# The first attention head's weights: loaded in the projection's stage or at attention's start

## The edit

The last two of the twelve "working rows" of 1024 elements are cut from `g.scratch` and become a buffer of their own, `g.tail`, which lives through attention. The projection uses it for its turned tiles, for `cos` and `sin` and for one row buffer, `mrows[1]`, which takes its first 512 elements. `g.wq` and `g.wkv` are views of the rest of it, and attention uses them in place of buffers of its own. SyncE loads head 0's weights at the end of its queue in the projection's stage, behind the use of `cos` and `sin`. The waits for the stores of `so` and of the modulation's rows leave the end of GpSimd's stream in the projection; attention's SyncE waits for them before its first load of `sm`, and its VectorE before its first maximum. Their semaphores, and `wt_in`, now outlive the projection's stage.

```diff
@@ class TurnedRows @@
-        self.y = scratch[:, NT * D:(NT + 2) * D].rearrange("p (j k n) -> p j k n", j=2, k=KD)
+        self.y = tail.rearrange("p (j k n) -> p j k n", j=2, k=KD)
@@ project_first @@
-        mrows = [g.scratch[:, n * BANK:(n + 1) * BANK] for n in (9, 2 * NT)]
+        mrows = [g.scratch[:, 9 * BANK:10 * BANK], g.tail[:, 0:BANK]]
...
-        cos, sin = (g.scratch[:, (NT + n) * D:(NT + n + 1) * D] for n in range(2))
+        cos, sin = (g.tail[:, n * D:(n + 1) * D] for n in range(2))
...
-        row_out = [ph.sem(f"row_out{j}") for j in range(2)]
+        so_out, row_out = g.so_out, g.row_out
...
                         if u + QUARTERS < N_QUARTERS:
                             quarter_in(u + QUARTERS)
+                sp.wait_ge(kpe_ready, 1)
+                head_weights(sp, g, 0)
...
-                for sem, n in ((s1_out, 16 * KD), (so_out, 16 * KD), (x_out, 32 * KD), *((r, 16 * len(MOD_BLOCKS)) for r in row_out)):
+                for sem, n in ((s1_out, 16 * KD), (x_out, 32 * KD)):
                     pool.wait_ge(sem, n)
@@ new function @@
+def head_weights(sp, g, head):
+
+    q_cols = g.io["w_uq"].rearrange("(k p) n -> p k n", p=P)
+    kv_cols = g.io["w_ukv"].rearrange("(k p) n -> p k n", p=P)
+    mine = QK if head % 2 == 0 else NOPE
+    sp.dma_start(g.wq[:, :, 0:mine], q_cols[:, :, ds(head * QK, mine)]).then_inc(g.wt_in, 16)
+    if head % 2 == 0:
+        sp.dma_start(g.wq[:, :, QK:], q_cols[:, :, ds((head + 1) * QK + NOPE, ROPE)]).then_inc(g.wt_in, 16)
+    sp.dma_start(g.wkv, kv_cols[:, :, ds(head * (NOPE + VD), NOPE + VD)]).then_inc(g.wt_in, 16)
@@ attention @@
-        wq = ph.sb("wq", [P, QL, QK + ROPE])
-        wkv = ph.sb("wkv", [P, KL, NOPE + VD])
+        wq, wkv = g.wq, g.wkv
...
-        wt_in = ph.sem("wt_in")
+        wt_in = g.wt_in
+        ph.sems += [g.wt_in, g.so_out, *g.row_out]
...
+        def stores_done(eng):
+
+            eng.wait_ge(g.so_out, 16 * KD)
+            for r in g.row_out:
+                eng.wait_ge(r, 16 * len(MOD_BLOCKS))
...
                         sp.wait_ge(full[b], earlier + 1)
-                    q_cols = io["w_uq"].rearrange("(k p) n -> p k n", p=P)
-                    kv_cols = io["w_ukv"].rearrange("(k p) n -> p k n", p=P)
-                    mine = QK if j == 0 else NOPE
-                    sp.dma_start(wq[:, :, 0:mine], q_cols[:, :, ds(head * QK, mine)]).then_inc(wt_in, 16)
-                    if j == 0:
-                        sp.dma_start(wq[:, :, QK:], q_cols[:, :, ds((head + 1) * QK + NOPE, ROPE)]).then_inc(wt_in, 16)
-                    sp.dma_start(wkv[:], kv_cols[:, :, ds(head * (NOPE + VD), NOPE + VD)]).then_inc(wt_in, 16)
+                        head_weights(sp, g, head)
                     if first:
                         sp.dma_start(cos[:], io["t_cos"]).then_inc(cs_in, 16)
                         sp.dma_start(sin[:], io["t_sin"]).then_inc(cs_in, 16)
+                        stores_done(sp)
...
                     split(head, j)
                     if first:
+                        stores_done(dve)
                         maximum(head, 0)
@@ program @@
-        g.scratch = sb("scratch", [P, (NT + 2) * D], scr, side="right")
+        g.scratch = sb("scratch", [P, NT * D], scr, side="right")
...
+                    g.tail = sb("tail", [P, 2 * D], att)
+                    g.wq = g.tail[:, BANK:BANK + QL * (QK + ROPE)].rearrange("p (k n) -> p k n", k=QL)
+                    g.wkv = g.tail[:, BANK + QL * (QK + ROPE):BANK + QL * (QK + ROPE) + KL * (NOPE + VD)].rearrange(
+                        "p (k n) -> p k n", k=KL)
+                    g.wt_in, g.so_out = nc.alloc_semaphore("wt_in"), nc.alloc_semaphore("so_out")
+                    g.row_out = [nc.alloc_semaphore(f"row_out{j}") for j in range(2)]
```

More of the change, by code:

```diff
@@ L392, with __init__ @@
 class TurnedRows:
-    def __init__(self, nc, g, ph, segments, norm, mod, at_shift, at_scale, scratch, tp, loads):
+    def __init__(self, nc, g, ph, segments, norm, mod, at_shift, at_scale, scratch, tail, tp, loads):
         self.nc, self.g, self.norm, self.mod, self.at_shift, self.at_scale, self.tp = nc, g, norm, mod, at_shift, at_scale, tp
@@ L748, in project_first @@
         norm = TurnedRows(nc, g, ph, [(g.io["ctx"], CT // 2, 1, 0), (g.io["x"], LT // 2, 0, N_CTX)],
-                          g.pa[:, PA_NORM1:PA_NORM1 + KD], g.mod1, 0, KD, g.scratch, tp, loads=False)
+                          g.pa[:, PA_NORM1:PA_NORM1 + KD], g.mod1, 0, KD, g.scratch, g.tail[:], tp, loads=False)
         early = {NT - 2: [(0, 0, 0)], NT - 1: [(0, 1, 0), (1, 0, 0)]}
@@ L754, in project_first @@
         key_split = ph.sem("key_split")
-        row_out = [ph.sem(f"row_out{j}") for j in range(2)]
+        so_out, row_out = g.so_out, g.row_out
         names = ("high", "low", "used", "ex_full", "ex_dve", "ex_act", "cs_in", "zeroed", "sq_taken", "sums_ready",
                  "root_ready", "lat_done", "kpe_ready", "kpe_high", "tap", "conv_done", "xc_done", "gated", "x_out",
-                 "s1_done", "s1_out", "so_out", "so_ready", "bias_in", "bias_used", "quarter", "mod_ready",
+                 "s1_done", "s1_out", "so_ready", "bias_in", "bias_used", "quarter", "mod_ready",
                  "row_ready", "dve_step", "gates_full", "grow_ready", "gt_full", "mul_step")
         (high, low, used, ex_full, ex_dve, ex_act, cs_in, zeroed, sq_taken, sums_ready, root_ready, lat_done,
-         kpe_ready, kpe_high, tap, conv_done, xc_done, gated, x_out, s1_done, s1_out, so_out, so_ready, bias_in, bias_used,
+         kpe_ready, kpe_high, tap, conv_done, xc_done, gated, x_out, s1_done, s1_out, so_ready, bias_in, bias_used,
          quarter, mod_ready, row_ready, dve_step, gates_full, grow_ready, gt_full, mul_step) = (
@@ L2691, in project_in @@
             norm = TurnedRows(nc, g, ph, [(g.xn[0:N_CTX], CT // 2, 1, 0), (g.xn[N_CTX:], LT // 2, 0, N_CTX)], gains,
-                              g.mod2, l * 24, l * 24 + KD, flat, ex, loads=True)
+                              g.mod2, l * 24, l * 24 + KD, flat, flat[:, NT * D:(NT + 2) * D], ex, loads=True)
         else:
```

## The program it belongs to

```python
def first_block(x, c, ctx, ...):
    h_l = modulate(rmsnorm(x, norm1[l]), sh1, sc1)
    h_c = modulate(rmsnorm(ctx, norm1[l]), sh1c, sc1c)
    out_c, out_l = mixer(h_c, h_l, ...)
    ...

def mixer(h_c, h_l, angles, last, w_in, q_norm, w_uq, kv_norm, w_ukv, ...):
    qlat_l, kvlat_l, krope_l, xm_l, z_l, gmla_l, gml_l = jnp.split(h_l @ w_in, splits, axis=-1)
    q_l, k_l, v_l = mla_qkv(qlat_l, kvlat_l, krope_l, q_norm, w_uq, kv_norm, w_ukv, angles)
    y_mla_l = attend(q_l, jnp.concatenate([k_c, k_l], 1), jnp.concatenate([v_c, v_l], 1))
    ...

def mla_qkv(q_lat, kv_lat, k_rope, q_norm, w_uq, kv_norm, w_ukv, angles):
    q = (rmsnorm(q_lat, q_norm) @ w_uq).reshape(B, T, MLA_HEADS, QK_NOPE + QK_ROPE)
    kv = (rmsnorm(kv_lat, kv_norm) @ w_ukv).reshape(B, T, MLA_HEADS, QK_NOPE + V_DIM)
    ...
```

## The kernel as it stood

| Quantity | Value |
|---|---|
| Median of three runs | 3521.19 us |
| Span of the profiled execution | 3521.4 us |
| TensorE busy (PE) | 3213.8 us, 91% |
| VectorE busy (DVE) | 1868.0 us, 53% |
| ScalarE busy (ACT) | 1437.6 us, 41% |
| GpSimd busy (POOL) | 664.9 us, 19% |
| Moved by DMA | 463.37 MB, mean 132 GB/s |

### Its profile

The page is one execution under the profiler, slowest core; times in us unless marked ns, Lnnn a source line. Parts: engine busy times, 40 slices in busy tenths (PEclk is TensorE's granted clock), DMA queues, the critical chain, the costliest instruction groups (busy, mean ns, idle before and its releaser), DMA issues. The chain is left out here.

```text
span 3521.4 us, 43016 instructions
## 1 busy us (share of the span) xinstructions
PE 3213.8 (91%) x17109; PEld 2595.3 (74%) x17109; DVE 1868.0 (53%) x2542; ACT 1437.6 (41%) x2001; POOL 664.9 (19%) x445
## 2 busy tenths in 40 slices
PE   7989998999999799694899999789998997999989
PEld 3867776778778677573787878578887776887867
DVE  4356874444444344646788888543415543153643
ACT  3222222333334244431777777441127534212740
POOL 1200001012111155300455554330000003000000
PEclk7999999999999899896999999899999997999999
DMA  6327555001000132324899999531101134211012
GB/s 200 117 64 238 186 183 166 31 24 44 24 26 24 55 119 63 132 90 167 328 388 378 388 379 383 186 104 49 36 19 35 49 102 168 60 43 41 16 73 84
DMA packets 245425, 463.37 MB, mean 132 GB/s; under 512 B 23648, under 2 KB 135385, under 8 KB 245229
## 3 DMA queue, kind: packets, MB, share of 16 engines
q1 hardware_dynamic: 227368, 401.70, 32.6%
q0 software_dynamic: 15264, 57.70, 4.9%
q10 hardware_dynamic: 2596, 1.20, 0.1%
HBM read 405.34 MB, written 55.22 MB: 131 GB/s over the span
## 5 line engine op out<-in xcount | busy, mean ns | idle before, releaser
L2600 DVE TENSOR_TENSOR exp_wl<-wts_raw,exp_wh 128x2048 fp32r<-128x2048 f32 x144 | 394.4, 2774 | 105.7 <-ACT exp_wh L2560 105.7
L2560 ACT ACTIVATE exp_wh<-wts_raw 128x2048 fp32r<-128x2048 f32 x192 | 368.0, 1919 | 196.0 <-PE exp_gate L2489 64.5
L2780 PE MATMUL pr_ps<-l_h_high,pr_wh 128*128 128x512 f32 (+1 forms) x896 | 335.1, 374 | 0.0
L2781 PE MATMUL pr_ps<-l_h_low,pr_wh 128*128 128x512 f32 (+1 forms) x896 | 329.7, 368 | 0.0
L2782 PE MATMUL pr_ps<-l_h_high,pr_wl 128*128 128x512 f32 (+1 forms) x896 | 329.0, 367 | 0.0
L2459 POOL TENSOR_TENSOR exp_wl<-wts_raw,exp_wh 128x2048 fp32r<-128x2048 f32 x48 | 229.4, 4779 | 265.2 <-ACT exp_wh L2560 265.2
L878 PE MATMUL in_ps<-iw_h_high,in_wh 128*128 128x512 f32 (+1 forms) x696 | 268.7, 386 | 0.0
L879 PE MATMUL in_ps<-iw_h_low,in_wh 128*128 128x512 f32 (+1 forms) x696 | 264.1, 380 | 0.0
L880 PE MATMUL in_ps<-iw_h_high,in_wl 128*128 128x512 f32 (+1 forms) x696 | 263.7, 379 | 0.0
L2954 DVE TENSOR_TENSOR pr_wl<-two_raw,pr_wh 128x512 fp32r<-128x512 f32 x84 | 57.8, 692 | 334.1 <-ACT pr_wh L2860 332.7
L1107 DVE SCALAR_TENSOR_TENSOR g_scratch<-g_scratch,g_c 128x512 f32<-128x512 f32 x240 | 180.5, 780 | 28.6 <-DMA g_scratch<-in_w_mod 13.5
(11 more groups left out here) (522 smaller groups left out, 7177.4 us busy)
## 6 DMA issues: line engine op xcount, KB each, us to landing
wts_raw<-in_w_e_gate SPq DMA_DIRECT2D x64, 1024.0 KB, 9.4
wts_raw<-in_w_e_up SPq DMA_DIRECT2D x64, 1024.0 KB, 9.0
wts_raw<-in_w_e_down SPq DMA_DIRECT2D x64, 1024.0 KB, 7.6
g_scratch<-in_w_mod SPq DMA_DIRECT2D x80, 512.0 KB, 4.6
two_raw<-in_w_in SPq DMA_DIRECT2D x84, 256.0 KB, 3.0
iw_raw<-in_w_in SPq DMA_DIRECT2D x74, 256.0 KB, 4.8
mod_w<-in_w_mod SPq DMA_DIRECT2D x4, 2048.0 KB, 11.7
wo_w<-in_w_out SPq DMA_DIRECT2D x2, 4096.0 KB, 13.2
```

The lines of the kernel that those rows point to most:

```text
L2560: act.activation(wh[:, m % RING], raw[:, m % RAW_RING], ACT.Copy).then_inc(high, 1)
L2600: dve.tensor_tensor(wl[:, m % RING], raw[:, m % RAW_RING], wh[:, m % RING].bitcast(F32), ALU.subtract).then_inc(low, 1)
L2780: nc.tensor.matmul(out, wh[:, slot, k, :], hi, start=h == 0 and k == 0, stop=False)
L2781: nc.tensor.matmul(out, wh[:, slot, k, :], lw, start=False, stop=False)
```

## Expected

TensorE was taken to set the pace, so time saved at the seam before attention reaches the end: 7.3 us of earlier start plus 1.5 us of clock, 8.8 us in all, gives 3512.4 us, between 3508.5 and 3516.5.

## On the chip

New time over old: 0.9972, so close to no change.

In the eight runs of each kernel, the changed kernel took 3507.86 us in the median (3503.65 to 3512.55) and the kernel before 3520.43 us (3515.88 to 3524.91). The ratio is 0.9972 with a 95% interval from 0.9963 to 0.9981, which is 9.9 us of 3520 (6.7 to 13.0). These ratios are not the quotients of the medians, which lie 12.6 and 7.3 us apart; that two ways to compare the same runs differ by more than 2 us shows how coarse the times are for an effect of this size. By the ratios the change makes the kernel faster by something between 5 and 10 us; their mean stands for 7.4 us.

What follows compares the result with a forecast made beforehand.

Steps and rivals of the forecast that it cites:

- What bounds the seam: Between projection and attention: TensorE idles 10.23 us, for the last store's landing and then 5.04 us of weight transfer.
- The crossing: Between projection and attention: all engines step into the next stage, estimated at 1 us; TensorE would start 7.3 us earlier.
- The clock: Attention's start: about six slow weight loads lose 2.6 us after the long pause; 1.5 us counted as won.
- The total: Whole kernel: 8.8 us gained, 3512.4 us, between 3508.5 and 3516.5; faster by over 0.2% given 0.72.
- the two waits: At the seam: the wait for GpSimd's last store and the 5.04 us for the weights; the change takes out both.
- a shift of the later stages: Later matmul stages: moved low-clock stretches cost more than the seam gives, ending near 3530 us; slower was given 0.04.
- The other rival: At the seam: only the load leaves the path, gain 5 us, counted as no difference; within 0.2% was given 0.24.

Runs made afterwards that it cites:

- the second measurement: The changed kernel, unedited, against the kernel before on another chip: medians 3509.38 us in 11 runs and 3516.68 us in 21, ratio 0.9986.

## Review

### Why the prediction was right

**The main cause is the pause of TensorE between projection and attention.** It fell from 10.23 to 3.45 us, 6.8 us, and the two measured gains, 9.9 and 4.9 us, lie on either side of it. With the new buffers alone, the weights loaded late and the stores waited for as before, the pause was 10.08 us and the time ratio 1.0001 (0.9990 to 1.0011). With the changed kernel's TensorE held back until 8.68 us of pause had passed, the ratio was 0.9989 beside 0.9986 of the changed kernel on the same chip, and the medians 3513.53 and 3509.38 us. That the pause came down by the early weights and the moved waits is shown by the traces; that the pause alone makes the whole gain in time is likely, but the times are too coarse to show it.

**What bounds the seam: right.** The prediction said that TensorE waits at the seam between the two stages for two things in a row, the landing of the last store and then the transfer of the weights. With the weights sent early alone the pause was 5.21 us, with the waits for the stores moved alone 8.44 us: 4.9 and 1.6 us, which add up to 6.5 of the 6.6 us between the kernel with the buffers alone and the changed one. This is the row of the last store in the kernel before, between 560 and 612 us (what, engine, size, us from issue to landing):

```profile
g_sm_dram<-g_scratch POOLq DMA_DIRECT2D x1, 512.0 KB, 2.9
```

It was issued at 593.51 us and so landed near 596.4, and the first issue of attention followed at 597.67. GpSimd waited there for ScalarE's stores of the modulation's rows as well, whose landing the profile doesn't give; which of the two ended last is open.

The Trainium skill, on the page "DMA: Bandwidth & Descriptors", section "Anatomy of one DMA — SWDGE (gpsimd) path", puts most of a transfer's fixed cost into the receipt of the write, and estimates 2.0 us plus the bytes at 436 GB/s. For the store of 512 KB that estimate is 3.2 us, and the trace of before has 2.9 us from issue to landing, 0.3 us less. A stage's end need not wait for this store: its data are read back only with the load for the last head, at 1081.5 us in the changed kernel, and what must not overtake it in attention can wait for it there.

**The crossing: sized too small, 1 us for 1.5.** The crossing is the step of all engines from one stage into the next. The prediction gave it 1 us behind the last issue of the projection's engines. ScalarE's issue of its rows ended at 595.32 (594.32 + 1.00) and SyncE's first of the new stage came at 596.79 in the changed kernel: 1.5 us. So TensorE gained 6.8 us in the pause, not 7.3. That the crossing counts from the end of this issue is an inference; no run moves it.

**The clock: this step was not borne out.** The prediction took 2.6 us as the cost of weight loads 0.86 us apart in place of 0.43, expected most of it to go with a pause of 3 us, and counted 1.5 us of it as won. The first 24 matmuls of attention took 12.95 us before, 2.4 us more than the 10.54 us at the full clock. The same kernel with the same pause of 3.45 us showed both cases: granted clock 0.50 from 597 to 602 us and 13.17 us for the first 24 matmuls in one execution, 1.00 and 10.54 us in another. Against the kernel before, the clock gave nothing in the first (0.2 us were lost) and 2.4 us in the second. So the pause and these 24 matmuls together gained 6.6 us in one and 9.2 us in the other, and the predicted 8.8 us lie between them. That 1.5 us is not far from the middle of the two is luck: there are only two executions, and neither shows it.

The Trainium skill's page "TensorE: Matmul & The Clock Gate", section "What's actually happening", says of a kernel's start that the number of matmuls at 1.2 GHz varies between runs of the same kernel. The two traces agree, and show it in mid-kernel: about six slow ones in one, none in the other.

**The total: the two waits were right, and the first median lies 0.6 us below the range.** Predicted were 3512.4 us, 8.8 less than before, in a range from 3508.5 to 3516.5. The ratio of 0.9972 gives 9.9 us (6.7 to 13.0) and of the second measurement 4.9 us (1.8 to 8.1); the changed kernel's first median was 3507.86 us. Runs of the kernel before alone spread from 3511.77 to 3527.84 us over all chips, so a range of 8 us was narrow for one measurement; the clock in other stages is a likely part of this spread, which no run isolates. Whether the kernel is faster by more than 0.2%, to which the prediction gave 0.72, is still not settled: one ratio says 0.28%, the other 0.14%.

**The rivals.** The prediction feared that a shift of the later stages would move stretches at the low clock and cost more than the seam gives. Such stretches do come and go, for instance a granted clock of 0.83 from 3040 to 3060 us in the profile of before and 1.00 in that of the changed kernel, with TensorE busy for all of the 20 us in both. They are worth several microseconds in a single execution, but not on one side: the profile of the kernel with the buffers alone was 7 us shorter than that of before while its times were the same. The other rival, that the crossing would cost as much as ever and only the load would leave the path, is refuted by the moved waits: the crossing came 2.37 us behind the start of the store's issue in place of 4.16, and the pause was 1.6 us shorter with them alone.

### What to carry to other kernels

Look at a seam between two stages as a chain of latencies in a row: the landing of the last store, the crossing, the landing of the first load. Loads of the next stage can be sent in the stage before if a dead buffer can take them, and waits for stores can move to the first instruction that reads the data or overwrites the buffer; here the two gave 4.9 and 1.6 us of pause and added up. An effect of 7 us of 3500 is read from the pause in the trace, as the times of this kernel spread by more. Before believing in a cause for the rest of a difference between two profiles, profile the same kernel twice.

### What was not expected of the hardware

The length of the pause alone does not settle the clock behind it. With 3.45 us of pause the first 24 matmuls took 13.17 us in one execution and 10.54 in another; with 5.21, 8.44 and 8.68 us of pause they took 12.16, 12.19 and 12.11 us, and with 10.08 and 10.23 us 13.02 and 12.95 us. With 1.18 us they took 10.54 us in the one profile there is.

The crossing between two stages took time of its own in the changed kernel, where the trace shows no transfer that an engine waits for there: 1.5 us from the end of the last issue to the first of the next stage. So 3.45 us of the pause stayed.
